# Table sets of ScalarE loaded by hand, logarithm and exponential from one set

### What is the reference?

```python
def rmsnorm(x, g):
    return x * rsqrt(mean(x * x) + EPS) * g          # rsqrt as Exp(-0.5 * Ln(.)) in the kernel
def l2norm(x):
    return x * rsqrt(sum(x * x) + EPS)
for l in range(DEPTH):
    h = modulate(rmsnorm(x, norm1_g[l]), sh1, sc1)   # shifts and scales from silu(c) @ w_mod
    # mixer A: silu(conv(q, k, v)), l2norm of q and k,
    #   g = -exp(a_log) * softplus(alpha + dt_bias), chunked gated delta rule, both directions
    # mixer B: windowed softmax attention
    y = (sigmoid(gate_a) * (ya @ w_oa) + sigmoid(gate_b) * (yb @ w_ob)) @ w_o
    x = x + g1 * y
    h = modulate(rmsnorm(x, norm2_g[l]), sh2, sc2)
    x = x + g2 * moe(h, ...)                         # 16 experts, top 2: silu(t @ w_gate) * (t @ w_up) @ w_down
return rmsnorm(x, final_g)
```

### Which lines change?

All table loads are now written in the program. `Ln` and `Exp` come from one set (`LN_EXP`), `Silu` from another (`SILU`). `decays` moves ahead of the first `silu` of each layer. ScalarE's stream:

```diff
+LN_EXP, SILU, EXP_TANH = "natural_log_exp_and_others", "silu_and_others", "exp_and_others"
 def layer(l):
     if l == 0:
         act.wait_ge(once["c_T"], 1)
+        act.preload_act_table_set(SILU)
         act.activation(sT[:, :, 0:2], crow_T[:, :, :], ACT.Silu).then_inc(once["c_silu"], 1)
+    act.preload_act_table_set(LN_EXP)
     ...
     for i in range(9):
         if i < 8:
             pad(l, i)
+        if i == 1:
+            decays(l, s, c0)
+            act.preload_act_table_set(SILU)
         if i:
             silu(l, i - 1)
-        if i == 1:
-            decays(l, s, c0)
         if i == 4:
+            act.preload_act_table_set(LN_EXP)
             act.wait_ge(s["gpre_z"], c0["gpre_z"] + 1)
             act.activation(eg[:, :, :], gcum[:, :, :], ACT.Exp)
             act.activation(egt[:, :, :], gtot[:, :, :], ACT.Exp)
             act.activation(ek[:, :, :], ek[:, :, :], ACT.Exp).then_inc(s["gpre_e"], 1)
+            act.preload_act_table_set(SILU)
         if i == 5:
             squares(l, 0)
         if i == 6:
+            act.preload_act_table_set(LN_EXP)
             l2_scale(l, 0)
+            act.preload_act_table_set(SILU)
             squares(l, 2)
+    act.preload_act_table_set(LN_EXP)
     l2_scale(l, 2)
     squares(l, 4)
     ...
     turned(l, 3)
+    act.preload_act_table_set(SILU)
     pad(l, 9)
     silu(l, 8)
     ...
+    act.preload_act_table_set(LN_EXP)
     pairs = att_pairs(l)
     ...
+    act.preload_act_table_set(SILU)
     act.wait_ge(s["routed"], c0["routed"] + 1)
     ...
     if l == DEPTH - 1:
+        act.preload_act_table_set(LN_EXP)
         act.wait_ge(s["comb"], c0["comb"] + 2)
```

### What does the profiler show before the change?

The page is one execution under the profiler, slowest core; times in us unless marked ns, Lnnn a source line. Parts: engine busy times, 40 slices in busy tenths (PEclk is TensorE's granted clock), DMA queues, the critical chain, the costliest instruction groups (busy, mean ns, idle before and its releaser), DMA issues.

```text
span 1953.7 us, 23702 instructions
## 1 busy us (share of the span) xinstructions
PE 1576.5 (81%) x9797; PEld 894.9 (46%) x9797; DVE 725.5 (37%) x1366; ACT 334.6 (17%) x676; POOL 177.0 (9%) x170
## 2 busy tenths in 40 slices
PE   3998888769999985999999819896877984877762
PEld 1335458534444353555554405553854433444441
DVE  1334666854453152000101045378584434100002
ACT  2254110340000010000000013630032000000001
POOL 1003201230000000000000010130021000000000
PEclk9999999779999976999999958998989995998896
DMA  9641234201223867999999151131321417999994
GB/s 337 260 162 40 81 115 123 87 1 65 72 79 132 310 223 285 365 373 371 370 375 367 66 207 44 66 97 33 98 87 42 152 55 293 368 386 383 381 390 156
DMA packets 179200, 385.52 MB, mean 197 GB/s; under 512 B 37806, under 2 KB 42054, under 8 KB 172950
## 3 DMA queue, kind: packets, MB, share of 16 engines
q1 hardware_dynamic: 162246, 343.92, 49.1%
q0 software_dynamic: 8080, 27.50, 4.4%
q10 hardware_dynamic: 8768, 12.59, 1.7%
HBM read 356.64 MB, written 27.33 MB: 197 GB/s over the span
## 4 chain that ended last, share of the span: by engine, by line
PE 59%; SPq 14%; DVE 13%; DMA 6%; ACT 4%; issue 3%; POOL 0%; ACTq 0%; DVEq 0%; POOLq 0%
PE bank L1147 13%; SPq L581 11%; PE bank L1248 7%; PE bank L873 5%; PE bank L960 5%; PE bank L1170 4%; PE bank L1276 4%; PE bank L1252 3%; PE bank L812 2%; SPq L521 2%; PE bank L1281 2%; PE bank L897 2%; DMA RING<-in_w_up 1%; PE bank L1078 1%; DVE RING L1895 1%
## 5 line engine op out<-in xcount | busy, mean ns | idle before, releaser
L1248 PE MATMUL bank<-RING,WORK 128*64 128x256 f32 x2048 | 252.1, 403 | 51.0 <-DMA RING<-in_w_gate 34.4
L1248 PEld LDWEIGHTS bank<-RING,WORK 128*64 128x64 f32 x2048 | 162.0, 145 | 141.8 <-issue 85.4
L1147 PE MATMUL bank<-RING,HT 128*128 128x512 f32 x384 | 165.7, 593 | 1.7 <-DVE WORK L2102 1.7
L873 PE MATMUL bank<-HT,RING 128*128 128x512 f32 (+1 forms) x384 | 161.3, 575 | 4.9 <-DVE HT L1731 3.3
L1276 PE MATMUL bank<-RING,WORK 128*64 128x512 f32 x512 | 127.5, 608 | 18.2 <-ACT WORK L1591 15.6
L2286 DVE TENSOR_TENSOR WORK<-bank,WORK 128x384 f32<-128x384 f32 (+1 forms) x32 | 15.7, 491 | 339.9 <-PE bank L1248 170.9
L812 PE MATMUL bank<-RING,HT 128*128 128x496 f32 (+3 forms) x320 | 114.2, 514 | 2.9 <-DMA RING<-in_w_in 2.9
L1147 PEld LDWEIGHTS bank<-RING,HT 128*128 128x128 f32 x384 | 72.8, 190 | 93.1 <-issue 90.9
L873 PEld LDWEIGHTS bank<-HT,RING 128*128 128x128 f32 x384 | 74.0, 197 | 86.5 <-issue 81.0
L2277 DVE COPY WORK<-bank 128x512 f32<-128x512 f32 x32 | 22.1, 692 | 186.1 <-PE bank L1281 115.0
L812 PEld LDWEIGHTS bank<-RING,HT 128*128 128x128 f32 x320 | 61.7, 194 | 52.9 <-issue 44.8
(11 more groups left out here) (337 smaller groups left out, 1895.1 us busy)
## 6 DMA issues: line engine op xcount, KB each, us to landing
RING<-in_w_gate SPq DMA_DIRECT2D x34, 2048.0 KB, 10.7
RING<-in_w_up SPq DMA_DIRECT2D x34, 2048.0 KB, 13.6
RING<-in_w_down SPq DMA_DIRECT2D x34, 2048.0 KB, 16.5
RING<-in_w_mod SPq DMA_DIRECT2D x24, 2048.0 KB, 9.0
RING<-in_w_in SPq DMA_DIRECT2D x18, 2048.0 KB, 8.5
RING<-in_w_o SPq DMA_DIRECT2D x4, 2048.0 KB, 7.7
expert_rows<-WORK ACTq DMA_DIRECT2D x64, 128.0 KB, 6.3
expert_rows<-RING POOLq DMA_DIRECT2D x1, 5120.0 KB, 19.3
```

The source lines that it names most:

```text
L873: mm = pe.matmul(bank[i % 2][:, n], w[:, k, (c % 4) * P:(c % 4 + 1) * P], HT[:, k, n], start=k == 0, stop=k == KD - 1)
L1147: mm = pe.matmul(bank[n % 8][:, :], lhs[:, k, t * P:(t + 1) * P], w[:, k0 + k, :], start=k == 0, stop=k == nk - 1)
L1248: mm = pe.matmul(bk[64 * q:64 * q + 64, 0:256], xT[:, u, k * C:k * C + 64], w[:, k, 256 * q:256 * q + 256], start=k == 0, stop=k == KD - 1)
```

### What were the times without the change?

| | |
|---|---|
| median of 3 runs | 1953.54 us (1947.62 to 1961.3) |
| the profiled execution: its own time / its span | 1955.52 us / 1953.7 us |
| mean granted clock of TensorE | 0.909 |
| busy: PE / DVE / ACT / POOL | 1576.5 / 725.5 / 334.6 / 177.0 us |
| chain that ended last, by engine | PE 59%, SPq 14%, DVE 13%, DMA 6%, ACT 4%, issue 3% |

### What was expected?

TensorE, or the weight stream in the last layer's experts, sets the pace nearly everywhere, so only loads ending a wait on the path count: 10.3 + 1.3 + 1.3 + 3.5 + 1 = 17.4 us, less 2, gives 1938 us, range 1929 to 1947.

### What happened to the run time?

Change in run time: -0.55%.

| | before | after |
|---|---|---|
| median | 1953.14 us (1947.62 to 1961.3, 9 runs) | 1943.73 us (1933.32 to 1946.56, 9 runs) |
| ratio, 95% interval | | 0.9945 [0.9925, 0.9966] |
| profiled execution: own time / span | 1955.52 / 1953.7 us | 1933.32 / 1931.5 us |
| mean granted clock of TensorE in it | 0.909 | 0.915 |

9.4 us less, 0.55%. The profiled execution of the changed kernel is its shortest, 10.4 us under its own median.

A forecast was written before the change was run, and what follows sets the result against it.

The forecast's parts named there:

- The norms: Ahead of each router, layer 1's first and the final one: both loads in the chain, 4 x 2.57 = 10.3 us.
- Layer 0's projections: One SiLU load moved off the chain, 1.3 us; five saved loads between 128 and 170 us, 3.5 us.
- The limit I put on that stretch: Layer 0, 128 to 170 us: TensorE's waits, 2.9 and 0.6 us, are all that five saved loads can give.
- Attention of layer 0: The load between logarithm and exponential is on the chain; removing it gives 1.3 us.
- Layer 1's projections: Layer 1: 1 us; the hand-set SiLU load gives back the exponential's saving, and TensorE is soon the bound again.
- The 2 us taken off for the weight stream: Last layer's experts: 2 us subtracted, as the weight stream starts earlier only as far as its slots come free earlier.
- The early decays: Layer 0's projections: they hold back the first SiLU by some 6 us, but nobody waits for it yet.

The follow-up runs named there:

- the second (1942.26 against 1955.22): The changed kernel run again with no edit, for a second trace, beside the kernel before: 1942.26 us (4 runs), ratio 0.9934 [0.9920, 0.9948].

### Why the time was right and the sum behind it was not

The main cause of the gain: in the q, k, v projections of layer 0, TensorE stood waiting for ScalarE behind table loads, and those loads are gone or sit in idle time now. With the projections' loads alone put back, the kernel took 1951.27 us against 1942.26 (ratio to the kernel before 0.9988 [0.9976, 1.0001] against 0.9934 [0.9920, 0.9948]); 9.0 of about 13 us hang on them. That edit also put the decays back behind the first SiLU; the waits that return with it, 1.28 and 2.90 us, are for ScalarE, with loads ahead of the work waited for. The loads in the norms brought 4.8 us (1947.05 us with those alone back, ratio 0.9953 [0.9936, 0.9970]), a size that the intervals leave open. With both back the kernel was the kernel before (1955.08 us, 0.9994 [0.9983, 1.0006]).

The forecast was 1938 us, 15.5 under the 1953.54 known then; 9.4 us were gained in the first comparison (1943.73 against 1953.14), 13 in the second (1942.26 against 1955.22). That its total came near was luck: the norms, the attention and layer 1's projections were put too high, and the projections of layer 0 too low.

- **The norms, forecast as the sure 4 x 2.57 = 10.3 us, brought about half.** This is the step that failed: that a load in the chain of waits gives its whole length. The two loads did leave the chain in each of the four. The final norm gave its length in full: in the kernel before, chain of waits,

```profile
1943.86 1.28 ACT L1579
1945.15 0.01 issue
1945.16 0.30 ACT small L1579
1945.45 0.02 issue
1945.47 1.28 ACT L1580
```

  and in the changed kernel, 3.1 us from the end of the squares to the next engine have become 0.6:

```profile
1924.23 0.31 ACT small L1592
1924.54 0.02 issue
1924.56 0.21 ACT small L1593
1924.77 0.02 issue
1924.79 0.18 DVE small L1695
```

  The first norm of layer 1 gave its length too, as far as single traces show (87.1 to 88.8 us without the loads, 90.1 to 91.9 with them, from the last experts to the next transposes). The norm ahead of layer 1's router gave nothing. TensorE waited 2.56 us less for the normalised rows (6.98 instead of 9.54 us), but the granted clock was 0.50 (1.2 GHz, against 0.90 in the kernel before) through the 32 small matmuls of the router, which took 6.85 us in all four traces without the loads and 3.85 to 4.04 in all four with them. From the end of the output projection to the first expert it was 72.7 to 73.0 us without the loads and 72.3 to 72.5 with them. With this norm's loads alone put back the kernel took 1940.48 us, a ratio of 0.9927 [0.9909, 0.9945], no more than without them (0.9934 [0.9920, 0.9948], on another chip).

  The norm ahead of layer 0's router gave its length and sometimes more. TensorE's wait fell from 7.69 to 5.13 us. But the last 32 small matmuls there, some 12 us later, took 6.85 us at a granted clock of 0.50 in the kernel before and 3.64 us at 1.00 in the changed one, so that the stretch from the end of the output projection to the first expert fell from 68.6 to 61.4 us. With the norms' loads alone back those matmuls stayed fast, and the stretch took 63.8 us. With this norm's loads alone back the kernel took 1945.74 us (0.9954 [0.9938, 0.9971]), 5.3 us over the kernel with only layer 1's router norm back, on the same chip. With those matmuls fast on both sides, the traces give 2.5 us for the final norm, 2.8 for layer 1's first, 2.4 and -0.5 for the two routers', about 7 in all, and the times 4.8; the intervals leave room for both.

- **Layer 0's projections, forecast at 1.3 + 3.5 = 4.8 us, gave 7 to 8** (226.2 to 227.0 us for the stretch, 233.7 to 234.6 with the loads back). The mechanism was right: one SiLU load off the chain (1.3 us; the sums start right behind TensorE's own work), and two waits between 128 and 170 us, of 2.90 and 0.64 us, that vanish. What was mis-sized is the worth of a wait. I counted its idle time, 2.9 us; the four matmuls behind it had a granted clock of 0.54 and took 3.37 us, and take 1.88 now that nothing stands in front of them. That is 1.5 us which no wait shows. Counted from the second unit of the projections, 7.1 us had come in by the matmul that starts at 164.13 us before and at 157.42 after; with a wait of 0.15 us and other small steps these terms make it up. The limit I put on that stretch, TensorE's idle time, was therefore too low a bound.

- **Attention of layer 0, forecast at 1.3 us, gave about that at first and kept less.** The load between logarithm and exponential was in the chain (371.63 us in the kernel before). Counted from the first matmul of the attention (357.85 us), the seven traces without the load were 0.7 to 1.0 us ahead at 379.4 us and 1.0 to 1.7 at 386.6, but in six of them the lead fell to about 0.4 us by 426 us, and at the merge it was 0.4 to 0.6 in four, 1.2, 1.9 and 2.3 in the others. The stretch from the inverses to the merge as a whole hides this (150.6 to 152.1 us without the load, 151.9 with it), as the inverses ahead of the attention took up to 1.3 us more. That is too little to be seen in the times: the kernel with all loads of projections and norms back stands at 0.9994 [0.9983, 1.0006]. I counted a load in the chain as a gain for good; in most traces it did not last to the end of the stage. What took it back was not tested.

- **Layer 1's projections, forecast at 1 us, show no gain** (109.8 to 114.2 us without the loads, 112.1 to 112.7 with them; two traces of the changed kernel alone are 4.1 us apart there).

- **The 2 us taken off for the weight stream were lost elsewhere, if at all.** From its start to the last matmul it took 239.6 us before, 239.7 to 240.4 in six traces after and 242.3 in one; it starts earlier by what came before. But 1.3 to 1.6 us went just ahead of it, in the first expert of layer 1, and there too to TensorE's clock. The first 64 matmuls took 8.40 us in the kernel before,

```profile
1653.01 8.40 PE L1248 MATMUL bank<-RING,WORK 128*64 128x256 f32 x64 [0.58 <-DVE WORK L2270]
```

  and 9.75 to 10.05 us in the six traces that have either part of the change, behind the same wait:

```profile
1630.60 9.75 PE L1249 MATMUL bank<-RING,WORK 128*64 128x256 f32 x64 [0.58 <-DVE WORK L2283]
```

  The granted clock of the first 7 us was 0.81 in the kernel before and 0.64 over the first 7.5 us in the changed one. In size this is near the 2 us; its place and its cause are others.

- **The early decays cost nothing.** The first SiLU starts at 78.77 us instead of 72.79, as forecast, and the matmuls of the projections follow each other as before until 108 us.

The Trainium skill ("ScalarE: Activation LUTs", section "What ACT_TABLE_LOAD costs") puts a switch of sets at 1283 ns for the load and some 1380 ns for a drain, 2.66 us in all. The load's 1283 ns is what every row here shows; the rest isn't there: in the final norm of the kernel before, 1.31 us lie between the end of the squares (1943.85) and the logarithm (1945.16). With 2.66 us each, an estimate from that section's figures, the eight loads of the norms would have been worth 21 us; the measurement decides. Its section "Table sets: the hidden batching unit" says that logarithm and exponential have a set in common, so the pair needs one load instead of two. The trace agrees: in the changed kernel's final norm 0.02 us lie between the two functions.

What stays open: single traces don't close the books. The stretches of layer 0's projections, layer 1's first norm and the final norm add up to about 12.5 us, layer 0's router adds 2.4 to 7.2, and the first expert takes 1.4 back: 13.5 to 18 us against 9.4 and 13 measured. The kernel before alone ranges from 1945.7 to 1961.4 us from run to run, and the same kernel differs in one stretch from trace to trace: the changed kernel reached the second projection unit of layer 0 at 64.1 us in one trace and at 60.6 in the other. What moving the decays did by itself was not measured.

### What carries over to other kernels?

Put a table load into an idle stretch of ScalarE, and give functions that alternate one set; but count a load only where the engine that sets the pace waits behind it, not by ScalarE's busy time (37.9 us less busy, 9.4 us gained). A wait of TensorE is worth its idle time plus or minus what the clock does behind it: look at the duration of the matmuls right behind the wait in both traces. And before the span of one profiled run is read as the gain, set it beside that kernel's median.

### What did the runs show of the hardware?

One table load took 1283 ns in every trace, and a load in front of a function put it off by about 1.3 us. A load in an idle stretch of ScalarE cost nothing: moved from 108.55 us to 104.12 us, where ScalarE stood idle, the load of the SiLU set no longer made TensorE wait (1.28 us before).

A shorter wait left TensorE slower. In layer 1's router, 9.54 us of waiting was followed by 32 small matmuls in 3.85 to 4.04 us, and 6.98 us by the same matmuls in 6.85 us, four traces against four; putting the two loads of that norm back alone brought the long wait and the fast matmuls back together. The eight transposes right behind the wait took 1.94 us in all eight traces, at a granted clock of 0.50 where it was read; the kinds differ in how soon the clock rose after them. In layer 0's router the same wait of 7.70 us was followed, some 12 us later, by 32 small matmuls in 3.64 us with only the norms' loads put back and in 6.85 us with the projections' loads back too, some 500 us earlier. So the length of the wait alone doesn't decide it; what does, no run here separates. The Trainium skill ("TensorE: Matmul & The Clock Gate", Part 1 on the clock gate) says that the gate is set by how busy the array has been lately and that the throttled state is the default. That agrees with the slow matmuls behind the 2.90 us wait in layer 0's projections (3.37, 3.55 and 3.78 us in the three kernels that have it, against 1.88 with no wait).
